# A two-layer hybrid decoder trunk on one core: attention values as weights with 512 moving columns, and part of VectorE's work moved to GpSimd

## The chip, the core and the metric

One core of a Trainium2 chip runs the whole computation in one launch. The metric is the device time of the launch in microseconds (us). Names of engines: TensorE (PE; its weight load is PEld), VectorE (DVE), ScalarE (ACT), GpSimd (POOL), SyncE (SP, which issues the DMAs).

## The reference

Batch 1, 512 tokens and 16 meta tokens in front (528 columns), width 2048, two layers, float32. Each layer is

```
xn = rms_norm(h);  proj = xn @ w_in
ya = rms_norm(HGRN2 recurrence, 4 heads of 128)
yb = sliding-window attention, 16 heads of 64, 2 key/value heads, window 128,
     meta tokens always visible, a sink per head:
     pr = exp(s - mx);  denom = sum(pr) + exp(sink - mx);  o = (pr / denom) @ v
yc = causal means over 2/4/8/16 tokens minus the token, a 128 x 128 map per group
h  = h + concat(ya * silu(ga), yb * silu(gb), yc * silu(gc)) @ w_out
```

The weights of a layer are 42 column chunks of w_in and 16 of w_out, each 2048 x 128.

## The kernel before

Everything is held transposed, channels on partitions and tokens on columns. The kernel is one loop over 116 **slots** (58 in each layer), and a slot is one 128-wide output chunk of a projection. A slot has 16 **ticks**; a tick is one block of 128 input channels. A number is split into a high part rounded to float32r and a low part, and a tick runs three products (high by high, low by high, high by low, L798) on 528 columns in two banks, or on 512 in one where the meta columns aren't needed in layer 1. The chunks' order is v, k, 8 q, 4 u (pooling), 4 gates, 3 for each of 4 HGRN heads, 12 gates, 16 outputs.

SP loads each chunk's weights (1 MB, three buffers) two slots ahead. During slot N, at ticks 2, 5, 8 and 11, ScalarE rounds a quarter of the next chunk's weights (w_hi, L422), and one tick later VectorE subtracts (w_low, L865). All other work is woven between the ticks by hand: each engine walks the same slots and ticks, and at each tick runs what a fixed table gives; an engine works in order and waits on semaphores.

Attention lies in slots 11 to 20. A **batch** is a query block b (0: the 16 meta tokens, 1 to 4: 128 tokens), one of two head groups j and a key/value head kv, so it has 4 heads: 20 batches in layer 0 and 16 in layer 1. A batch has four **jobs**, one for each head; `att_job` gives 5 jobs to every 8 ticks, so that a batch takes 6.4 ticks. At job 0 TensorE writes the scores of a head (L640, two products, banks 0 and 1 of ps_mix in turn) and VectorE adds the mask, takes the maximum and writes them to SBUF (L1063). The lags say how many jobs later the rest follows: 4 the exponent (ScalarE, with the sum), 6 transposes of a pair of heads into bank 2 (L654) and their copy to a_pt, 9 the 16 meta columns of four heads, packed by GpSimd (L408), transposed (L666) and copied (L1081), 11 the values (L683, L688) and the normalisation (L1089 to L1093), 13, once for two batches, the transposes of the outputs (L700) and their copy into y (L1101). Once for two batches the query columns are stacked as high and low (L537, L1246). In `values` the probabilities are the weights:

```
for i in range(4):
    for s in range(0 if b >= 2 else 1, 2):
        last = pe.matmul(o[:, DH * i:DH * i + DH], pts[:, i // 2, i % 2, s],
                         vb[:, b - 1 + s, DH * kv:DH * kv + DH], ...
```

that is 64 moving columns of float32, for each head and key block, behind one meta product of 256 columns. Slots 11 to 14 also hold VectorE's pooling sums, slots 15 to 18 and others a gate (three operations of 528 or 512 columns). From slot 21 on each HGRN head takes 48 ticks; its levels come every 3 ticks, and a level on TensorE (L724) waits for VectorE's update of h_k in the level before (L1151).

## Time and profile before

| | |
|---|---|
| median of 3 runs (lowest, highest) | 1631.59 us (1631.11, 1631.74) |
| profiled execution: device time, span | 1631.37 us, 1629.6 us |
| TensorE busy, granted clock | 99 per cent, 1.00 |
| VectorE, ScalarE, GpSimd busy | 56, 40, 1 per cent |
| attention, layer 0 and layer 1 | slots from 152.8 to 351.0 us and from 956.1 to 1144.4 us |

The profile is of one execution. The share of busy time of an engine is an average over stages; which engine a stage waits for is read from the waits and from windows of that stage.

### The profile page before, as it was taken

How to read it: one execution, taken by the hardware profiler on the slowest of the kernel's cores; microseconds unless marked ns; L12 is line 12 of the kernel's file. 1: busy time of each engine (PE TensorE's matmuls, PEld its weight loads, DVE VectorE, ACT ScalarE, POOL GpSimd, SP SyncE). 2: the span in 40 equal slices, each digit the busy share in tenths (PEclk: the TensorE clock that was granted, in tenths of full speed). 3: DMA queues.
4: the chain of work that ended last, by engine and by line, in shares of the span. 5: the costliest groups of instructions: out<-in, count | busy, mean ns of one | idle time of the engine just before them, and what ended most of it. 6: DMA issues, size and time to landing. Idle time of an engine off the chain costs nothing.

```text
span 1629.6 us, 27470 instructions
## 1 busy us (share of the span) xinstructions
PE 1609.7 (99%) x11174; PEld 1481.2 (91%) x11174; DVE 915.1 (56%) x1897; ACT 645.5 (40%) x1280; POOL 20.8 (1%) x78
## 2 busy tenths in 40 slices
PE   6999999999999999999999999999999999999999
PEld 6999999999999999999998899888999878888887
DVE  7777877645666554434335678774555664443231
ACT  7676455423223332323237774553223233232121
POOL 0000000000000000000000000000000000000000
PEclk9999999999999999999999999999999999999999
DMA  6222211112121222434342221111212212234441
GB/s 252 84 100 78 79 34 46 53 53 78 53 78 53 80 102 85 150 118 157 118 144 79 103 78 53 53 52 53 78 53 78 72 59 101 81 130 138 135 156 65
DMA packets 28013, 147.22 MB, mean 90 GB/s; under 512 B 3568, under 2 KB 3696, under 8 KB 12656
## 3 DMA queue, kind: packets, MB, share of 16 engines
q1 hardware_dynamic: 27888, 145.46, 25.5%
q8 instruction: 89, 1.46, 0.4%
q14 instruction: 36, 0.29, 0.1%
HBM read 136.86 MB, written 8.52 MB: 89 GB/s over the span
## 4 chain that ended last, share of the span: by engine, by line
PE 96%; DVE 2%; issue 1%; ACT 0%; DMA 0%; SPq 0%; DVEq 0%
PE ps_gemm L798 80%; PE ps_mix L688 3%; PE ps_mix L724 3%; PE ps_mix L640 2%; PE ps_mix L654 2%; PE ps_mix L683 1%; PE ps_gemm L616 1%; DVE rstd L883 1%; PE ps_mix L768 1%; PE ps_mix L770 0%; PE ps_mix L700 0%; PE ps_mix L757 0%; PE ps_mix L719 0%; DVE w_lo L865 0%; DMA w_stage<-in_w_in 0%
## 5 line engine op out<-in xcount | busy, mean ns | idle before, releaser
L798 PE MATMUL ps_gemm<-x_hi,w_hi 128*128 128x264 f32 (+1 forms) x2240 | 560.7, 315 | 12.4 <-DVE w_lo L865 10.2
L798 PE MATMUL ps_gemm<-x_hi,w_lo 128*128 128x264 f32 (+1 forms) x2240 | 542.3, 307 | 0.0
L798 PE MATMUL ps_gemm<-x_lo,w_hi 128*128 128x264 f32 (+1 forms) x2240 | 541.8, 307 | 0.0
L798 PEld LDWEIGHTS ps_gemm<-x_hi,w_hi 128*128 128x128 f32 x2240 | 363.5, 189 | 34.9 <-DVE w_lo L865 11.0
L798 PEld LDWEIGHTS ps_gemm<-x_hi,w_lo 128*128 128x128 f32 x2240 | 363.1, 189 | 19.3
L798 PEld LDWEIGHTS ps_gemm<-x_lo,w_hi 128*128 128x128 f32 x2240 | 362.5, 189 | 16.4
L865 DVE TENSOR_TENSOR w_lo<-w_stage,w_hi 128x512 fp32r<-128x512 f32 x464 | 305.5, 689 | 104.0 <-ACT w_hi L422 92.6
L422 ACT ACTIVATE w_hi<-w_stage 128x512 fp32r<-128x512 f32 x464 | 265.4, 618 | 169.5 <-DVE z L943 122.7
L798 PE MATMUL ps_gemm<-mixed_hi,w_lo 128*128 128x264 f32 (+1 forms) x768 | 205.3, 322 | 0.0
L798 PE MATMUL ps_gemm<-mixed_lo,w_hi 128*128 128x264 f32 (+1 forms) x768 | 205.0, 321 | 0.0
L798 PE MATMUL ps_gemm<-mixed_hi,w_hi 128*128 128x264 f32 (+1 forms) x768 | 203.8, 320 | 0.0
L943 DVE TENSOR_TENSOR z<-ps_gemm,res 128x528 f32<-128x528 f32 (+1 forms) x32 | 22.4, 700 | 215.9 <-PE ps_gemm L798 215.9
L798 PEld LDWEIGHTS ps_gemm<-mixed_hi,w_hi 128*128 128x128 f32 x768 | 128.1, 188 | 11.6
L798 PEld LDWEIGHTS ps_gemm<-mixed_hi,w_lo 128*128 128x128 f32 x768 | 127.7, 188 | 10.9
L798 PEld LDWEIGHTS ps_gemm<-mixed_lo,w_hi 128*128 128x128 f32 x768 | 126.9, 188 | 11.2
L955 DVE TENSOR_TENSOR z<-ps_gemm,rstd 128x528 f32<-128x528 f32 (+1 forms) x76 | 53.2, 700 | 143.4 <-PE ps_gemm L798 129.6
L476 ACT ACTIVATE ta<-z 128x528 f32<-128x528 f32 (+1 forms) x40 | 25.5, 638 | 186.0 <-DVE z L955 186.0
L567 ACT ACTIVATE a_pt<-ps_mix 128x512 f32<-128x512 f32 (+1 forms) x64 | 34.7, 542 | 123.7 <-PE ps_mix L654 123.6
L1063 DVE CUSTOM_DVE_ANT_0 a_p<-ps_mix,cst,prm_sb 128x272 f32<-128x272 f32 (+2 forms) x144 | 63.2, 439 | 28.3 <-PE ps_mix L640 22.8
L555 ACT ACTIVATE a_p<-a_p,att_stat 128x272 f32<-128x272 f32 (+2 forms) x144 | 66.3, 462 | 0.0
L428 ACT ACTIVATE x_hi<-z,prm_sb 128x528 fp32r<-128x528 f32 x16 | 11.8, 737 | 132.1 <-DVE z L943 132.1
L688 PEld LDWEIGHTS ps_mix<-a_v,a_pt 128*128 128x128 f32 x448 | 52.4, 191 | 10.6 <-issue 10.6
(169 smaller groups left out, 1407.4 us busy)
## 6 DMA issues: line engine op xcount, KB each, us to landing
w_stage<-in_w_in SPq DMA_DIRECT2D x83, 1024.0 KB, 4.8
w_stage<-in_w_out SPq DMA_DIRECT2D x32, 1024.0 KB, 5.2
x_in<-in_xT SPq DMA_DIRECT2D x4, 1056.0 KB, 9.9
res<-in_xT SPq DMA_DIRECT2D x16, 264.0 KB, 5.4
h1T<-z SPq DMA_DIRECT2D x16, 264.0 KB, 5.8
res<-h1T SPq DMA_DIRECT2D x16, 264.0 KB, 5.2
out<-z SPq DMA_DIRECT2D x16, 256.0 KB, 5.5
rope<-in_c_rope SPq DMA_DIRECT2D x2, 528.0 KB, 4.7
```

What stands on the lines that cost most here:

```text
L422: act.activation(wh[:, N % 2, 4 * q:4 * q + 4], wst[:, N % 3, 4 * q:4 * q + 4], ACT.Copy)\
L476: act.activation(ta_[:, cols], zz[:, cols], ACT.Tanh, scale=0.5).then_inc(s_th, 1)
L555: act.activation(pr[0:nq, Q % 2, i, band(b)], pr[0:nq, Q % 2, i, band(b)], ACT.Exp, bias=st_neg[0:nq, Q % 4, i:i + 1], accum_out=st_den[0: ...
L567: act.activation(pts[:, i // 2, :, first:2], M[:, 2].rearrange("p (i s q) -> p i s q", i=2, s=2)[:, :, first:2], ACT.Copy)\
L640: ins = pe.matmul(M[0:nq, J % 2, band(b)], qT, keys, start=k_part is kh, stop=k_part is kl)
L654: ins = pe.transpose(M[:, 2, c:c + P], pr[:, Q % 2, 2 * pair + i, key:key + P], eye)
L688: last = pe.matmul(o[:, DH * i:DH * i + DH], pts[:, i // 2, i % 2, s], vb[:, b - 1 + s, DH * kv:DH * kv + DH], start=False, stop=i == 3 an ...
L724: ins = pe.matmul(bank[0:P - s, 64 * b:64 * b + 64], hk[:, P * b:P * b + P - s], rhs, start=True, stop=True)
L798: ins = pe.matmul(g[:, bank, 0:size], ws, xs[:, k, c:c + size], start=tick == 0 and i == 0, stop=tick == TICKS - 1 and i == 2)
L865: dve.tensor_tensor(wl[:, N % 3, ks], wst[:, N % 3, ks], wh[:, N % 2, ks].bitcast(F32), ALU.subtract)\
L955: signal(dve.tensor_tensor(halves(dst, c0, w), src, halves(rstd, c0, w), ALU.mult), s_z)
L1063: signal(dve.tensor_tensor_reduce(pr[0:nq, Q % 2, i, band(b)], M[0:nq, J % 2, band(b)], mask, DH ** -0.5, sink, ALU.add, ALU.max, st_mx[0: ...
```

## The change

Values: the values of a key/value head become the weights (high half in 64 columns, low half in the other 64), and the transposed probabilities of four heads move, 512 columns in float32r, once as high and once as low part. The result is already transposed; rows of the high and the low value are added (ScalarE copies one half across, VectorE adds). Meta probabilities are split on GpSimd too, and spread to a block diagonal over the four heads by VectorE. The normalisation of each batch and the transposes of the outputs are gone: denominators are gathered, inverted and transposed once for a layer, written to DRAM, loaded back broadcast over 64 partitions, and multiplied into y in slots 23 and 25. Jobs, now called **cells**, take 1.0, 1.6 or 1.9 ticks after the query block. VectorE's order in a cell has the low halves and the sums ahead of the maximum. The low parts of the weights of chunks 12 to 20 are made by GpSimd. In the diff, unchanged helpers and declarations are left out.

```diff
-EXP_LAG, PAIR_LAG, META_LAG, VALUE_LAG, OUT_LAG = 4, 6, 9, 11, 13
-
-
-def att_job(n, tick):
-
-    at = (n - ATT_SLOT) * TICKS + tick - ATT_TICK
-    if at < 0 or (at and at * 5 // 8 == (at - 1) * 5 // 8):
-        return None
-    return at * 5 // 8
+EXP_LAG, PAIR_LAG, META_LAG, VALUE_LAG, OUT_LAG = 4, 6, 9, 11, 12
+RECIP_LAG, RECIP_T_LAG, RECIP_OUT_LAG = 14, 15, 16
+CELL_TICKS = {0: 1.0, 1: 1.6, 2: 1.9, 3: 1.9, 4: 1.9}
+LEAD_TICKS, TAIL_TICKS, TAIL_CELLS = 1.0, 1.2, 17
...
+RECIP_LOAD_SLOTS, RECIP_SLOTS, RECIP_TICK = (22, 24), (23, 25), 6
...
+def att_cells(layer):
+
+    jobs, t, at = ATT_B[layer], 0.0, {}
+    for c in range(ATT_LEAD + 4 * len(jobs) + TAIL_CELLS):
+        at[int(t)] = c
+        q = (c - ATT_LEAD) // 4
+        t += LEAD_TICKS if q < 0 else TAIL_TICKS if q >= len(jobs) else CELL_TICKS[jobs[q][0]]
+    return at
...
+WLO_POOL = range(ATT_SLOT + 1, 21)
+
+
+def low_on_pool(N):
+    return N % NC in WLO_POOL
...
-        pts, a1 = place("a_pt", [P, 2, 2, 2, P], F32, ml_at)
-        vm, a1 = place("a_vmeta", [P, 2, 4, DH], F32, a1)
-        on, a1 = place("a_on", [P, 4, 2, DH], F32, a1)
+        pth, a1 = place("a_pt_hi", [P, 2, 4, P], F32R, ml_at)
+        ptl, a1 = place("a_pt_lo", [P, 2, 4, P], F32R, a1)
...
+            def load_recips(layer, j):
+
+                blocks = len(ATT_B[layer]) // 4
+                all_ = rdD[0:16 * blocks].rearrange("(b j v i) q -> j v i b q", j=2, v=2, i=4)
+                for kv in range(2):
+                    rows = slice(64 * kv, 64 * kv + 64)
+                    for i in range(4):
+                        real = all_[j, kv, i, blocks - NBLK:].unsqueeze(0).broadcast_to([64, NBLK, P])
+                        sp.dma_start(rdb[rows, i, N_META:].rearrange("p (b q) -> p b q", b=NBLK), real)\
+                          .then_inc(s_rdi, 16)
+                        if blocks > NBLK:
+                            meta = all_[j, kv, i, 0, 0:N_META].unsqueeze(0).broadcast_to([64, N_META])
+                            sp.dma_start(rdb[rows, i, 0:N_META], meta).then_inc(s_rdi, 16)
...
-                    sp.wait_ge(s_avb, 2 * layer + 2)
-                    sp.wait_ge(s_avz, layer + 1)
-                    for i in range(4):
-                        sp.dma_start(vm[16 * i:16 * i + 16, :, i, :],
-                                     vb[0:N_META, 0, :].rearrange("p (v d) -> p v d", v=2)).then_inc(s_avm, 16)
+                    sp.wait_ge(s_avb, 4 * layer + 4)
+                    sp.wait_ge(s_avl, 4 * layer + 4)
+                    for i in range(8):
+                        sp.dma_start(vm[16 * i:16 * i + 16].bitcast(F32), vs[0:N_META, 0].bitcast(F32)).then_inc(s_avm, 16)
+                if n == RECIP_LOAD_SLOTS[0]:
+                    rows = 4 * len(ATT_B[layer])
+                    sp.wait_ge(s_rde, layer + 1)
+                    sp.dma_start(rdD[0:rows], rdt[0:rows]).then_inc(s_rdo, 16)
+                    sp.wait_ge(s_rdo, 16 * (layer + 1))
+                    load_recips(layer, 1)
+                if n == RECIP_LOAD_SLOTS[1]:
+                    sp.wait_ge(s_rdm, 8 * layer + 4)
+                    load_recips(layer, 0)
...
+            def w_low(N, q):
+
+                pool.wait_ge(s_whi, 4 * N + q + 1)
+                ks = slice(4 * q, 4 * q + 4)
+                pool.tensor_tensor(wl[:, N % 3, ks], wst[:, N % 3, ks], wh[:, N % 2, ks].bitcast(F32), ALU.subtract)\
+                    .then_inc(s_wlp, 1)
...
+                pool.tensor_copy(pmc[0:nq, Q % 2, 0, heads], src).then_inc(s_apc, 1)
+                pool.wait_ge(s_apc, 2 * Q + pair + 1)
+                pool.tensor_tensor(pmc[0:nq, Q % 2, 1, heads], src, pmc[0:nq, Q % 2, 0, heads].bitcast(F32),
+                                   ALU.subtract).then_inc(s_apm, 1)
...
+                        act.activation(pth[:, first:2, heads],
+                                       M[:, 2].rearrange("p (s i q) -> p s i q", s=2, i=2)[:, first:2], ACT.Copy)\
                            .then_inc(s_ape, 1)
...
+                        act.activation(ol[rows, 0:4 * nq], M[other, 3, 0:4 * nq], ACT.Copy).then_inc(s_aol, 1)
...
-                    pe.wait_ge(s_ape, no)
+                    pe.wait_ge(s_apl, no)
...
-                    pe.wait_ge(s_aoe, Q)
-                    pe.wait_ge(s_aod, Q // 2)
+                    pe.wait_ge(s_aod, Q)
                 if b:
-                    pe.wait_ge(s_ape, pairs_before(layer, q + 1))
+                    pe.wait_ge(s_apl, pairs_before(layer, q + 1))
                 if q == 0:
-                    pe.wait_ge(s_avm, 64 * (layer + 1))
-                o = M[0:nq, 3, 0:256]
-                last = pe.matmul(o, pmt[0:64, 0:nq], vm[0:64, kv].rearrange("p i d -> p (i d)"),
-                                 start=True, stop=b == 0)
+                    pe.wait_ge(s_avm, 128 * (layer + 1))
+                o = M[:, 3, 0:4 * nq]
+                last = pe.matmul(o, vm[:, kv], bd[:, :, 0:nq], start=True, stop=b == 0)
                 if b:
-                    for i in range(4):
-                        for s in range(0 if b >= 2 else 1, 2):
-                            last = pe.matmul(o[:, DH * i:DH * i + DH], pts[:, i // 2, i % 2, s],
-                                             vb[:, b - 1 + s, DH * kv:DH * kv + DH],
-                                             start=False, stop=i == 3 and s == 1)
+                    for s in range(0 if b >= 2 else 1, 2):
+                        for part in (pth, ptl):
+                            last = pe.matmul(o, vs[:, b - 1 + s, kv], part[:, s].rearrange("p i q -> p (i q)"),
+                                             start=False, stop=s == 1 and part is ptl)
                 last.then_inc(s_apv, 1)
 
-            def outputs_t(layer, q):
-
-                Q = ATT_Q0[layer] + q
-                b = ATT_B[layer][q][0]
-                nq = N_META if b == 0 else P
-                pe.wait_ge(s_aoe, Q + 1)
-                for i in range(4):
-                    ins = pe.transpose(M[:, 3, P * i:P * i + nq], on[0:nq, i].rearrange("p v d -> p (v d)"),
-                                       eye[0:nq, 0:nq])
-                ins.then_inc(s_aot, 1)
+            def recips_t(layer):
+
+                rows = 4 * len(ATT_B[layer])
+                pe.wait_ge(s_rdc, layer + 1)
+                pe.wait_ge(s_amx, 4 * (ATT_Q0[layer] + len(ATT_B[layer])))
+                pe.transpose(M[0:rows, 0, 0:P], den[:, 0:rows], eye).then_inc(s_rdt, 1)
...
+                        pe.wait_ge(s_wlp if pool_low else s_wlo, lows_before(N, pool_low) + tick // 4 + 1)
...
-                signal(dve.tensor_copy(pmt[0:64, 0:nq], M[0:64, 1, BAND:BAND + nq]), s_ame)
-
-            def att_normalise(layer, q):
+                signal(dve.tensor_tensor(bd[:, :, 0:nq], M[:, 1, BAND:BAND + nq].unsqueeze(1).broadcast_to([P, 4, nq]),
+                                         head_rows.unsqueeze(2).broadcast_to([P, 4, nq]), ALU.mult), s_ame)
...
+            def att_probs_low(layer, q, pair):
+                no = pairs_before(layer, q) + pair
+                first = 0 if ATT_B[layer][q][0] >= 2 else 1
+                heads = slice(2 * pair, 2 * pair + 2)
+                dve.wait_ge(s_ape, no + 1)
+                signal(dve.tensor_tensor(ptl[:, first:2, heads],
+                                         M[:, 2].rearrange("p (s i q) -> p s i q", s=2, i=2)[:, first:2],
+                                         pth[:, first:2, heads].bitcast(F32), ALU.subtract), s_apl)
+
+            def att_out(layer, q):
+
                 Q = ATT_Q0[layer] + q
                 b, j, kv = ATT_B[layer][q]
                 nq = N_META if b == 0 else P
+                rows = slice(64 * kv, 64 * kv + 64)
                 dve.wait_ge(s_aes, Q + 1)
                 dve.wait_ge(s_aex, 4 * Q + 4)
-                link(dve.tensor_tensor(st_rd[0:nq, Q % 4], st_den[0:nq, Q % 4], st_es[0:nq, Q % 4], ALU.add))
-                link(dve.reciprocal(st_rd[0:nq, Q % 4], st_rd[0:nq, Q % 4]))
-                dve.wait_ge(s_apv, Q + 1)
-                rd = st_rd[0:nq, Q % 4].unsqueeze(2).broadcast_to([nq, 4, DH])
-                signal(dve.tensor_tensor(on[0:nq, :, kv], M[0:nq, 3, 0:256]
-                                  .rearrange("p (i d) -> p i d", i=4), rd, ALU.mult), s_aoe)
-
-            def att_out(layer, q):
-                Q = ATT_Q0[layer] + q
-                b, j, kv = ATT_B[layer][q]
-                nq = N_META if b == 0 else P
-                dve.wait_ge(s_aot, Q // 2 + 1)
-                signal(dve.tensor_copy(y[:, 4 + 4 * j:8 + 4 * j, blk(b)],
-                                M[:, 3].rearrange("p (i q) -> p i q", i=4)[:, :, 0:nq]), s_aod)
+                link(dve.tensor_tensor(den[0:nq, 4 * q:4 * q + 4], st_den[0:nq, Q % 4], st_es[0:nq, Q % 4], ALU.add))
+                dve.wait_ge(s_aol, Q + 1)
+                signal(dve.tensor_tensor(y[rows, 4 + 4 * j:8 + 4 * j, blk(b)],
+                                         M[rows, 3, 0:4 * nq].rearrange("p (i q) -> p i q", i=4),
+                                         ol[rows, 0:4 * nq].rearrange("p (i q) -> p i q", i=4), ALU.add), s_aod)
+
+            def att_recips(layer):
+                signal(dve.reciprocal(den[:], den[:]), s_rdc)
...
+            def att_apply_recips(layer, j):
+
+                c = slice(0 if layer == 0 else N_META, T)
+                dve.wait_ge(s_rdi, recip_loads(layer, 2 - j))
+                for i in range(4):
+                    m = 4 + 4 * j + i
+                    signal(dve.tensor_tensor(y[:, m, c], y[:, m, c], rdb[:, i, c], ALU.mult), s_rdm)
...
-                    if tick - 1 in HI_TICKS and N + 1 < NTOT:
+                    if tick - 1 in HI_TICKS and N + 1 < NTOT and not low_on_pool(N + 1):
...
+                    at = att_at(layer, n, tick, PAIR_LAG + 1)
+                    if at and at[1] % 2 == 1 and ATT_B[layer][at[0]][0]:
+                        att_probs_low(layer, at[0], at[1] // 2)
+                    at = att_at(layer, n, tick, OUT_LAG + 1)
+                    if at and at[1] == 0:
+                        att_out(layer, at[0])
                     at = att_at(layer, n, tick, META_LAG)
                     if at and at[1] == 0:
                         att_meta_out(layer, n, tick, at[0])
                     at = att_at(layer, n, tick, 0)
                     if at:
                         att_mask_max(layer, *at)
-                    at = att_at(layer, n, tick, VALUE_LAG)
-                    if at and at[1] == 0:
-                        att_normalise(layer, at[0])
-                    at = att_at(layer, n, tick, OUT_LAG)
-                    if at and at[1] == 0 and ATT_B[layer][at[0]][2] == 1:
-                        att_out(layer, at[0])
+                    last = (len(ATT_B[layer]) - 1, 0)
+                    if att_at(layer, n, tick, RECIP_LAG) == last:
+                        att_recips(layer)
+                    if att_at(layer, n, tick, RECIP_OUT_LAG) == last:
+                        att_recips_out(layer)
+                    if n in RECIP_SLOTS and tick == RECIP_TICK:
+                        att_apply_recips(layer, 1 - RECIP_SLOTS.index(n))
+                    if n == 2 and tick == 2:
+                        att_v_low(layer)
```

## Rows read from the trace of the kernel before

**Rows 1.** The page, part 1: busy time, share of the span, instructions

```profile
PE 1609.7 (99%) x11174; PEld 1481.2 (91%) x11174; DVE 915.1 (56%) x1897; ACT 645.5 (40%) x1280; POOL 20.8 (1%) x78
```

**Rows 2.** Waits of TensorE, largest and smallest of five: total, times, longest (us)

```profile
PE ps_gemm L798 <- DVE w_lo L865: 10.2, 3, 9.1
...
PE ps_gemm L798 <- DVE x_lo L872: 0.9, 3, 0.3
```

**Rows 3.** Windows of slots 14 and 16 of layer 0, 14 and 15 of layer 1

```profile
core 0: us, PE busy (x) PEld busy (x) DVE busy (x) ACT busy (x) POOL busy (x), PEclk, DMA share, GB/s
199.80:220.40 20.60, 20.60 (x164) 19.45 (x163) 17.33 (x50) 8.90 (x31) 1.44 (x5) 1.00 0.14 52
243.10:265.70 22.60, 22.60 (x184) 21.63 (x183) 16.91 (x46) 13.49 (x39) 1.06 (x5) 1.00 0.15 51
999.60:1021.80 22.20, 22.20 (x169) 20.57 (x168) 17.94 (x53) 10.30 (x34) 1.42 (x5) 1.00 0.13 49
1021.80:1044.80 23.00, 23.00 (x140) 19.57 (x140) 18.63 (x50) 10.99 (x32) 1.36 (x5) 1.00 0.14 47
```

**Rows 4.** The chain of work by line, 152 to 352 us (layer 0)

```profile
by line: PE ps_gemm L798 60.9%; PE ps_mix L688 13.6%; PE ps_mix L640 8.2%; PE ps_mix L654 6.3%; PE ps_mix L683 6.1%; PE ps_mix L700 2.1%; PE ps_gemm L616 1.8%; PE ps_mix L666 1.1%
```

**Rows 5.** The chain of work by line, 956 to 1145 us (layer 1)

```profile
by line: PE ps_gemm L798 61.0%; PE ps_mix L688 14.4%; PE ps_mix L640 7.9%; PE ps_mix L654 6.5%; PE ps_mix L683 5.3%; PE ps_gemm L616 2.1%; PE ps_mix L700 1.8%; PE ps_mix L666 0.9%
```

**Rows 6.** The chain in order of time: start, us; 264-column and 512-column chunks

```profile
49.79 11.74 PE ps_gemm L798 x96
...
869.83 11.11 PE ps_gemm L798 x48
```

**Rows 7.** Timeline of TensorE, one values group: start, busy us

```profile
247.09 0.29 PE L640 MATMUL ps_mix<-a_k_lo,a_q_stack 128*128 128x272 f32 x1
247.31 0.70 PE L683 MATMUL ps_mix<-a_vmeta,a_pmt 64*128 64x256 f32 x2
247.94 2.00 PE L688 MATMUL ps_mix<-a_v,a_pt 128*128 128x64 f32 x16
249.77 0.50 PE L654 MATMUL ps_mix<-cst,a_p 128*128 128x128 f32 x3
```

**Rows 8.** VectorE's groups by shape: busy us, mean ns, idle before

```profile
L865 DVE TENSOR_TENSOR w_lo<-w_stage,w_hi 128x512 fp32r<-128x512 f32 x464 | 305.5, 689 | 104.0 <-ACT w_hi L422 92.6 <-DVE h_att_tail L1125 1.6 <-DVE att_stat L1063 0.2
L1063 DVE CUSTOM_DVE_ANT_0 a_p<-ps_mix,cst,prm_sb 128x272 f32<-128x272 f32 x96 | 47.9, 499 | 19.1 <-PE ps_mix L640 15.7 <-DVE att_stat L1063 1.0 <-DVE ta L1010 0.4
...
L1246 DVE TENSOR_TENSOR a_q_stack<-y,a_q_stack 64x512 fp32r<-64x512 f32 x32 | 22.0, 687 | 1.1
L1093 DVE TENSOR_TENSOR a_on<-ps_mix,att_stat 128x256 f32<-128x256 f32 x32 | 13.6, 424 | 28.3 <-PE ps_mix L688 28.1
...
L1081 DVE COPY a_pmt<-ps_mix 64x128 f32<-64x128 f32 x32 | 9.0, 282 | 9.3 <-PE ps_mix L640 7.1 <-PE ps_mix L666 1.7
...
L1089 DVE TENSOR_TENSOR att_stat<-att_stat 128x4 f32<-128x4 f32 x32 | 5.2, 161 | 1.0
```

**Rows 9.** GpSimd's two kinds; timeline of a copy beside VectorE

```profile
L408 POOL COPY a_pmeta<-a_p x72: 200/211/699, 166.9 to 1119.9; 128x32 f32<-128x32 f32 x64, 16x32 f32<-16x32 f32 x8
L398 POOL MEMSET a_vmeta<- x2: 528/530/531, 33.9 to 837.8; 128x512 f32 x2
...
274.65 0.69 DVE L865 TENSOR_TENSOR w_lo<-w_stage,w_hi 128x512 fp32r<-128x512 f32 x1
274.86 0.55 POOL L408 COPY a_pmeta<-a_p 128x32 f32<-128x32 f32 x1 [2.33 <-ACT a_p L555]
```

**Rows 10.** Timeline of one HGRN level in slot 25 of layer 0

```profile
424.84 0.44 DVE L1135 COPY_PREDICATED h_att<-level_mask,ps_mix 96x256 f32<-96x256 uint8 x1 [0.55 <-PE ps_mix L724]
...
425.98 0.42 DVE L1151 TENSOR_TENSOR h_k<-h_k,h_tot 128x256 f32<-128x256 f32 x1
...
426.99 0.68 PE L724 MATMUL ps_mix<-h_qp,h_k 128*64 128x64 f32 x8
```

**Rows 11.** DMA: SP's issue time (ns) and a weight load's landing

```profile
L366 SPq DMA_DIRECT2D a_vmeta<-a_v x8: 592/594/732, 47.1 to 869.3; - x8
...
w_stage<-in_w_in SPq DMA_DIRECT2D x83, 1024.0 KB, 4.8
```

145 lines of the change are left out of this document (96 added, 49 removed).

## The prediction

> **What bounds the kernel now.** I read the page first, for the share of each engine: the reader is to see TensorE busy for all of the span, VectorE for a bit over half, GpSimd for almost nothing [rows 1]. Then the waits of TensorE, to learn whether "busy" means that nothing holds it up: there are five entries, the largest 10.2 us and the smallest 0.9 us, together 15.3 us, and asked for the two attention stretches (152 to 352 us and 956 to 1145 us) the same view has none [rows 2]. So TensorE sets the time, every instruction taken from it there shortens the kernel, and every wait put there lengthens it. Third, the windows of four slots in these stretches, because a total of VectorE hides where it is full: it is busy 17.33 of 20.6 us, 16.91 of 22.6, 17.94 of 22.2 and 18.63 of 23.0, that is 84, 75, 81 and 81 per cent, with a granted clock of 1.00, the higher level of 2.4 GHz [rows 3]. That is the reserve which the change draws on. Last, the chain of work split by line inside the two stretches, which says what each kind of attention matmul costs in elapsed time and not in overlapping busy time [rows 4, 5].
>
> **TensorE, removed.** In layer 0 (200 us) the chain gives L688 (probabilities by values) 13.6 per cent, L683 (meta values) 6.1 and L700 (transposes of outputs) 2.1, so 27.2 + 12.2 + 4.2 = 43.6 us [rows 4]. In layer 1 (189 us) it gives 14.4, 5.3 and 1.8 per cent, so 27.2 + 10.0 + 3.4 = 40.6 us [rows 5]. All three lines go: 84.2 us. As a check by one batch: the two L683 start at 247.31, the sixteen L688 at 247.94 and the next group at 249.77, which is 0.63 + 1.83 = 2.46 us [rows 7]; 16 records for 8 matmuls in the code show that each float32 product is run as two.
>
> **TensorE, added.** A batch becomes one meta product and two products per key block (high and low probabilities), all float32r with 512 moving columns: 5 for each of 24 batches with two key blocks, 3 for each of 8 with one, so 144, and 4 with 64 columns. The price is that of the same kind of matmul in layer 1: 48 in 11.11 us, 0.231 us each [rows 6]. 144 x 0.231 = 33.3 us. The four small ones and the two transposes of the denominators take at most 0.12 us each by the 264-column row (96 in 11.74 us) [rows 6], 0.7 us. Together 34.0 us. Scores, the transposes of probabilities and of the meta part keep their counts. Net: 84.2 - 34.0 = 50.2 us less. A large stationary block with few columns is replaced by few wide products, so a price below 0.231 has no reason; at the two-record price of float32 (0.46 us) the added part would be 67.3 us and the net 16.9 us, an end that I exclude, since both operands are declared float32r, and the scores ahead of the group in the timeline, with such operands, take one record each [rows 7].
>
> **VectorE, slot by slot.** In the gate slot from 243.1 us, the change takes away four w_low of 0.69 us (2.8), 2.5 normalisations of 0.42 with a small operation of 0.16 (1.5), 2.5 meta copies of 0.28 (0.7) and 1.25 output copies priced as the other 512-column operations at 0.69 (0.9): 5.9 us [rows 8]. Cells of 1.9 ticks let 16 / 7.6 = 2.1 batches into a slot and not 2.5, which takes 0.4 of the other work of a batch (four maxima of 0.50 and their reads, small operations, one stacking of 0.69: about 3.5 us), 1.4 us. It adds for each batch two low halves, one spread meta block and one sum, four operations of 0.69 us: 2.1 x 2.76 = 5.8 us [rows 8]. So 16.9 - 5.9 - 1.4 + 5.8 = 15.4 us. TensorE's slot shrinks at the same time. It is 22.6 us, of which 11.74 a bare chunk [rows 6], so 10.9 us for 2.5 batches, 4.35 each; a batch now costs 4.35 - 2.46 - 0.21 (7.6 us of L700 over 36 batches) + 5 x 0.231 = 2.84 us, and the slot 11.74 + 2.1 x 2.84 = 17.7 us. VectorE is then full to 87 per cent. The same steps for the slot from 1021.8 us give 18.63 - 5.9 - 1.4 + 5.8 = 17.1 us against 11.1 + 2.1 x 3.25 = 17.9 us, 96 per cent; the pooling slots before it come out near 95. The cover that was 4 to 6 us a slot is 1 to 2.
>
> **GpSimd and the shared port.** 72 w_low move to GpSimd, and its meta copies are followed by a subtraction each. No row shows such a subtraction of 512 columns on GpSimd. From below stands its memset of the same size, 0.53 us; from above its copy of 32 columns in 0.21 us, scaled by 16 to 3.4 us [rows 9]. I take their geometric mean, 1.3 us; four a slot are 5.4 of 17.7 us, so GpSimd itself is never late: each is asked for at ticks 3 to 12 of one slot and needed in the next. But the two engines get in each other's way. The copy at 274.86 takes 0.55 us in place of 0.21, and it lies under the w_low of VectorE from 274.65 to about 275.3, which has two SBUF inputs [rows 9]. The Trainium skill has this as a rule ("SBUF — State Buffer", SBUF: two separate sides): a VectorE instruction with two SBUF inputs and a GpSimd instruction hold the shared ports exclusively and the other one blocks. By that rule, the trace agrees. In the change GpSimd's instructions are the long ones, and VectorE's wait. The Trainium skill ("GPSIMD Engine Reference", 4.1 Engine selection) also speaks against the move: elementwise work belongs on VectorE, GpSimd being about 2x slower with two inputs; its 3.1 table (4497 ns for 2048 columns) gives an estimate of 1.1 us for ours, with which the sum below would be about 2 us smaller. In my sum, some 7 instructions of VectorE a slot have two SBUF inputs (4 stackings, 3 of the gate); each meets a running w_low with probability 5.4 / 17.7 = 0.3 and waits half of it, 0.67 us: 1.4 us a slot. VectorE is then at 95 per cent in ordinary slots and at 100 to 104 in the fullest.
>
> **What stalls follow.** TensorE's scores use two banks in turn, so VectorE may be about one cell (2.2 us) behind. The tight place is the cell in which a pair of batches is stacked (2 x 0.69), summed, spread and maximised (0.69 + 0.69 + 0.50): 3.3 us, then the low half of the next cell, 0.69, for which the values product of the cell after it waits. That is 4.0 us and small operations within two cells of 4.4; the gate's 1.4 us in the same stretch makes TensorE wait about 1 us. I take 2 us in each of the four fullest slots (two a layer) and 0.5 us in each of ten others: 13 us, with 0 and 34 us as ends (none, and 2 us in each of 17).
>
> **Denominators.** They are applied at tick 6 of slots 23 and 25, four products of 528 columns, about 0.71 + 0.03 us each, 3.0 us. In slot 23 no matmul of the HGRN head waits then. In slot 25 they stand ahead of a level of the second head: VectorE idled 0.55 us before its mask at 424.84, ended the level at 426.40, and TensorE used it at 426.99, 0.59 us later [rows 10]. So 3.0 - 0.55 - 0.59 = 1.8 us of wait in each layer, 3.6 us. What hides the loads: 17 issues of SP at 0.59 us are 10 us, the transfer of 1 MB 4.8 us by the weights' row, more in rows of 512 bytes [rows 11], against at least 22 ticks, 16 us, until VectorE asks; the next weights are issued at the next slot, which SP reaches before that. If that cover is gone, VectorE waits and all w_low behind it. The split of the values in slot 2 adds about 2 us on VectorE where it idles.
>
> **Sum.** The profiled execution took 1631.4 us, span 1629.6, the median of the runs is 0.2 us above it. 1631.4 - 50.2 + 3.6 + 13 = 1597.8; I say 1598 us, 2 per cent faster.
>
> **Rivals.** *No stalls in attention* (VectorE keeps up, GpSimd's instructions fall into gaps): 1631.4 - 50.2 + 0 to 4 = 1581 to 1586 us. For it: no wait exists at 84 per cent today [rows 2, 3]. Against: 96 per cent. *VectorE becomes the bound*: 17 slots with 2 to 3 us each, 34 to 50 us, so 1619 to 1635 us. For it: the fullest slots are at 100 and above with the port. Against: most are not. *Slower, by the port alone*: if a w_low on GpSimd takes d us, VectorE's delay in a slot is 7 x (4d / 17.7) x d / 2 = 0.79 d squared; 2 us of it are covered, and the gain of 47 us over 18 slots is used up at 2.6 us more, so from d = 2.4 us. At d = 3.4 it is 9.1 us, 7.1 uncovered in 18 slots, 128 us: 1713 us. *Late denominators*: each of four waits at about 10 us with TensorE behind it, about 1630 us, no change.
>
> **Chances.** The forecast (1586 to 1611) 0.60; no stalls 0.22; VectorE the bound 0.10, of which 0.02 ends within 0.2 per cent and 0.01 above; slower by the port 0.04; late denominators 0.04, half of it faster, the rest split between same and slower. Measurement of this kernel tells 0.2 per cent, 3.3 us, from no change. Faster 0.91, same 0.03, slower 0.06. The range takes in the no-stall case down to 1582 and the milder part of the bound VectorE up to 1618.
>
> **What would show it.** Right: L688 and L683 replaced by 512-column records 0.23 us apart; VectorE above 85 per cent in slots 13 to 19; new waits of TensorE on the low halves or the maximum, of 1 to 2 us, 13 us in all; two waits of 1.8 us on h_k. Wrong: two records for each product, w_low on GpSimd beyond 2 us, waits on the broadcasts, or no new waits in attention.

## The result, and the profile after

The changed kernel takes 1625.6 us, the median of six runs (1625.0 to 1627.3), against 1631.55 us for the kernel before in the same series (1631.1 to 1631.7). The ratio is 0.9966, 95 per cent interval 0.9953 to 0.9978. The profiled execution took 1625.5 us, with a span of 1623.7. The direction was forecast and the size was not: 6 us in place of 33, outside the range of 1582 to 1618.

First the page, part 1 (busy time, share of the span, instructions), the answer to [rows 1]:

```profile
PE 1575.7 (97%) x10732; PEld 1447.9 (89%) x10732; DVE 954.0 (59%) x1864; ACT 668.2 (41%) x1320; POOL 141.4 (9%) x220
```

TensorE is busy for 34 us less, and its share fell too: a part of what was taken from it came back as waits, and a part as time at a lower clock (experiment 1), which counts as busy. The waits are in the next view, the waits of TensorE in the changed kernel (total, times, longest, us), where [rows 2] had five small entries and none in attention:

```profile
PE ps_mix L772 <- DVE a_pt_lo L1186: 11.6, 15, 1.4
PE ps_mix L730 <- DVE att_stat L1149: 10.3, 10, 1.8
PE ps_gemm L883 <- DVE w_lo L950: 9.8, 3, 8.7
PE ps_mix L808 <- DVE h_k L1269: 5.0, 5, 2.0
```

The third is the start-up wait that was there before. The first two are new: the meta product of a values group waits for the low probabilities, and scores wait until VectorE has read the bank that they write. Both have VectorE behind them. The fourth holds the two waits for the denominators.

The removal on TensorE worked as forecast. This is the changed kernel's timeline of one values group, to be laid beside [rows 7]:

```profile
289.75 0.40 PE L772 MATMUL ps_mix<-a_pmeta_t,a_vmeta 128*128 128x512 f32 x1
289.98 0.39 PE L776 MATMUL ps_mix<-a_pt_hi,a_v 128*128 128x512 f32 x1
290.21 0.40 PE L776 MATMUL ps_mix<-a_pt_lo,a_v 128*128 128x512 f32 x1
290.45 0.40 PE L776 MATMUL ps_mix<-a_pt_hi,a_v 128*128 128x512 f32 x1
290.68 0.40 PE L776 MATMUL ps_mix<-a_pt_lo,a_v 128*128 128x512 f32 x1
290.92 0.60 PE L744 MATMUL ps_mix<-cst,a_p 128*128 128x128 f32 x4
```

Each product is one record, 0.23 us after the last one, and the group takes 290.92 - 289.75 = 1.17 us where it took 2.46.

The windows of four slots say what VectorE has left. (The slots from 999.6 and 1021.8 us that the section of rows and the prediction call 14 and 15 of layer 1 are 13 and 14; the same two are shown here. In the same way the stretch from 956.1 to 1144.4 us is slots 10 to 19 of layer 1; its slots 11 to 20 run from 967.9 to 1156.2.)

```profile
core 0: us, PE busy (x) PEld busy (x) DVE busy (x) ACT busy (x) POOL busy (x), PEclk, DMA share, GB/s
206.80:227.00 20.20, 17.44 (x132) 16.36 (x131) 17.64 (x42) 10.14 (x30) 9.20 (x12) 1.00 0.15 54
248.70:267.80 19.10, 18.18 (x139) 17.20 (x139) 16.84 (x37) 12.43 (x32) 7.37 (x12) 1.00 0.15 50
999.60:1019.20 19.60, 17.38 (x130) 16.28 (x129) 16.37 (x40) 10.74 (x32) 9.16 (x12) 1.00 0.17 56
1019.20:1043.10 23.90, 20.97 (x109) 16.94 (x108) 21.31 (x46) 11.84 (x31) 8.98 (x14) 1.00 0.17 51
```

VectorE is busy for 87, 88, 84 and 89 per cent, and yet TensorE, which was busy to the last hundredth in [rows 3], is idle for 0.9 to 2.9 us in each.

The table gives each stage's elapsed time, from VectorE's first read of one chunk's result to that of another, in the profiled executions. "Forecast" is before less 50.2 us in attention, without the forecast waits. The three columns on the right are experiments told below. Sums are of the rounded rows.

| us | before | changed | forecast, no waits | port freed | all three cures | port freed, two cures |
|---|---|---|---|---|---|---|
| attention, layer 0 (slots 11 to 20) | 198.2 | 187.8 | | 180.9 | 183.6 | 179.0 |
| attention, layer 1 | 188.2 | 183.7 | | 173.3 | 175.1 | 171.7 |
| attention, sum | 386.4 | 371.5 | 336.2 | 354.2 | 358.7 | 350.7 |
| above the forecast without waits | | 35.3 | 0 | 18.0 | 22.5 | 14.5 |
| TensorE idle in both attention stretches | 0.0 | 25.0 | | 11.5 | 15.1 | 8.6 |
| slot 25, both layers | 30.1 | 37.0 | 30.1 | 37.0 | 30.1 | 30.1 |

Attention gave 14.9 us, slot 25 took 6.9 back, all else 2.1: 14.9 - 6.9 - 2.1 = 5.9, the measured difference. The idle row is the length of the two stretches less TensorE's busy time in them. It is smaller than the excess over the forecast because a stretch at the lower clock counts as busy, and so does the modelled end of the matmul in front of each wait.

**Where VectorE's time went.** VectorE's groups by shape, in the changed kernel (busy us, mean ns, idle before):

```profile
L1186 DVE TENSOR_TENSOR a_pt_lo<-ps_mix,a_pt_hi 128x512 fp32r<-128x512 f32 x48 | 33.2, 692 | 20.2 <-ACT a_pt_hi L646 19.1
L1364 DVE TENSOR_TENSOR a_q_stack<-y,a_q_stack 64x512 fp32r<-64x512 f32 x32 | 27.0, 845 | 1.1
L1123 DVE SCALAR_TENSOR_TENSOR z<-z,y 128x528 f32<-128x528 f32 x16 | 13.3, 829 | 0.6
L1153 DVE TENSOR_SCALAR att_stat<-att_stat 128x4 f32<-128x4 f32 x32 | 11.7, 365 | 3.8 <-DVE att_stat L1149 0.5
```

The stacking took 687 ns before [rows 8] and takes 845; the new low half, which has one operand in PSUM, takes 692 and is not touched. Experiment 2 shows that the cause is GpSimd. Its new subtraction:

```profile
L460 POOL TENSOR_TENSOR w_lo<-w_stage,w_hi 128x512 fp32r<-128x512 f32 x72 | 97.1, 1354 | 869.6 <-ACT w_hi L497 869.3
```

### The profile page after: what moved, and what is told of

Its sections match the earlier page's. It is cut to its first block, busy times and chain, and to the rows that moved or that the text cites. A ratio compares the mean times of both kernels' runs of the same rounds, so it can differ in the third digit from the quotient of the medians.

```text
span 1623.7 us, 26845 instructions
## 1 busy us (share of the span) xinstructions
PE 1575.7 (97%) x10732; PEld 1447.9 (89%) x10732; DVE 954.0 (59%) x1864; ACT 668.2 (41%) x1320; POOL 141.4 (9%) x220
## 4 chain that ended last, share of the span: by engine, by line
PE 85%; DVE 11%; issue 2%; ACT 2%; DMA 0%; DVEq 0%; SPq 0%
PE ps_gemm L883 74%; PE ps_mix L808 3%; PE ps_mix L776 1%; PE ps_gemm L705 1%; DVE a_pt_lo L1186 1%; PE ps_mix L730 1%; DVE a_q_stack L1364 1%; PE ps_mix L744 1%; DVE a_pmeta_t L1167 1%; DVE y L1200 1%; PE ps_mix L772 1%; DVE z L1041 1%; DVE tb L1096 1%; DVE rstd L968 1%; PE ps_mix L852 1%
## 5 line engine op out<-in xcount | busy, mean ns | idle before, releaser
L883 PE MATMUL ps_gemm<-x_hi,w_hi 128*128 128x264 f32 (+1 forms) x2240 | 562.9, 316 | 11.6 <-DVE w_lo L950 9.8
L950 DVE TENSOR_TENSOR w_lo<-w_stage,w_hi 128x512 fp32r<-128x512 f32 x392 | 256.3, 689 | 74.6 <-ACT w_hi L497 64.9
L460 POOL TENSOR_TENSOR w_lo<-w_stage,w_hi 128x512 fp32r<-128x512 f32 x72 | 97.1, 1354 | 869.6 <-ACT w_hi L497 869.3
L883 PEld LDWEIGHTS ps_gemm<-mixed_hi,w_hi 128*128 128x128 f32 x768 | 127.8, 188 | 11.6
L883 PEld LDWEIGHTS ps_gemm<-mixed_hi,w_lo 128*128 128x128 f32 x768 | 127.5, 188 | 10.9
L646 ACT ACTIVATE a_pt_hi<-ps_mix 128x512 fp32r<-128x512 f32 (+1 forms) x64 | 34.9, 545 | 96.4 <-PE ps_mix L744 95.9
L1149 DVE CUSTOM_DVE_ANT_0 a_p<-ps_mix,cst,prm_sb 128x272 f32<-128x272 f32 (+2 forms) x144 | 63.4, 441 | 18.6 <-PE ps_mix L730 14.1
```

The lines of the kernel that those rows point to most:

```text
L460: pool.tensor_tensor(wl[:, N % 3, ks], wst[:, N % 3, ks], wh[:, N % 2, ks].bitcast(F32), ALU.subtract)\
L646: act.activation(pth[:, first:2, heads], M[:, 2].rearrange("p (s i q) -> p s i q", s=2, i=2)[:, first:2], ACT.Copy)\
L883: ins = pe.matmul(g[:, bank, 0:size], ws, xs[:, k, c:c + size], start=tick == 0 and i == 0, stop=tick == TICKS - 1 and i == 2)
L950: dve.tensor_tensor(wl[:, N % 3, ks], wst[:, N % 3, ks], wh[:, N % 2, ks].bitcast(F32), ALU.subtract)\
L1149: signal(dve.tensor_tensor_reduce(pr[0:nq, Q % 2, i, band(b)], M[0:nq, J % 2, band(b)], mask, DH ** -0.5, sink, ALU.add, ALU.max, st_mx[0: ...
```

## The experiments

All times are medians, each with its ratio to the kernel before on the same chip and the 95 per cent interval.

**1. The denominators' second half one slot later.** In slot 26 no level of a head waits for VectorE at that tick.

```diff
-RECIP_LOAD_SLOTS, RECIP_SLOTS, RECIP_TICK = (22, 24), (23, 25), 6
+RECIP_LOAD_SLOTS, RECIP_SLOTS, RECIP_TICK = (22, 24), (23, 26), 6
```

> The second half of the denominators is multiplied in at slot 26, where the HGRN head has no level waiting, and not at slot 25. Theory A (the wait on h_k and the clock that falls to its lower level behind it): the wait of 2.0 us and some 1.5 us at the lower clock go in each layer, so 7 us less than the changed kernel, about 1618.5 us, slots 25 back to 15.3 and 14.8 us, and no stretch at the lower clock after 400 us except one in layer 1's attention. Theory B (the clock falls for another reason): only 4 us less, and the lower clock stays near 420 and 1226 us.

Measured: 1620.3 us (1618.0 to 1621.3), 0.9929 [0.9915, 0.9944]. Both waits and both stretches at the lower clock behind them are gone, and slot 25 is back at 15.3 and 14.8 us, as theory A said. Slot 25 had lost 3.4 and 3.5 us, though the wait was 2. The timeline and the windows of the changed kernel say why:

```profile
414.27 2.92 DVE L1220 TENSOR_TENSOR y<-y,a_rden 128x528 f32<-128x528 f32 x4
...
418.93 0.65 PE L808 MATMUL ps_mix<-h_qp,h_k 128*64 128x64 f32 x8 [1.81 <-DVE h_k L1269]
```

```profile
407.40:426.20 18.80, 16.99 (x136) 16.65 (x135) 12.28 (x27) 3.33 (x6) 0.00 (x0) 0.91 0.17 57
...
419.50:423.00 3.50, 3.50 (x20) 3.50 (x19) 2.21 (x6) 0.00 (x0) 0.00 (x0) 0.58 0.02 5
```

Behind the wait TensorE, busy almost without a gap, runs for about 3.4 us at a granted clock near 0.5 (the third column from the right; 0.58 over this window), the lower of its two levels, 1.2 GHz. That costs about 1.6 us more. The profiled changed kernel has four such stretches (from 38, 420, 1075 and 1226 us), the kernel before none until its last 0.2 us. The gain is 5.3 us and not 6.9, as other stretches come and go from one execution to the next; this version's own profile has one of 6.8 us at 176 and one of 3.4 us at 1074 us, both in attention.

**2. The port freed.** GpSimd writes the same tile at the same points but reads nothing for it. The kernel leaves out the low part of these weights.

```diff
-                pool.tensor_tensor(wl[:, N % 3, ks], wst[:, N % 3, ks], wh[:, N % 2, ks].bitcast(F32), ALU.subtract)\
+                pool.memset(wl[:, N % 3, ks].bitcast(F32), 0.0)\
```

> GpSimd's 72 low parts of the weights become memsets to zero of the same tiles (the low product of the weights of chunks 12 to 20 is left out of the result): GpSimd reads no SBUF there and is busy 0.53 us and not 1.35. VectorE's instructions stay as they are. Theory P (the shared ports delay VectorE and cause the waits in attention): VectorE's stacking goes from 0.83 back to 0.69 us, its gate product from 1.19 to 0.71, and of some 31 us of waits in the two attention stretches over 20 go, so about 1605 us. Theory B (the burst of VectorE's own work in the cell where a pair of batches is stacked): the ports' delays go, but the waits behind the stacking stay, 5 to 10 us less, about 1618 us.

Measured: 1607.5 us (1604.9 to 1608.1), 0.9850 [0.9835, 0.9865], 18.1 us below the changed kernel. The page's first part and VectorE's groups of this version:

```profile
PE 1570.1 (98%) x10732; PEld 1444.5 (90%) x10732; DVE 929.2 (58%) x1864; ACT 668.3 (42%) x1320; POOL 80.4 (5%) x220
```

```profile
L1186 DVE TENSOR_TENSOR a_pt_lo<-ps_mix,a_pt_hi 128x512 fp32r<-128x512 f32 x48 | 33.2, 691 | 21.7 <-ACT a_pt_hi L646 20.8
L1364 DVE TENSOR_TENSOR a_q_stack<-y,a_q_stack 64x512 fp32r<-64x512 f32 x32 | 22.0, 686 | 1.1
...
L1153 DVE TENSOR_SCALAR att_stat<-att_stat 128x4 f32<-128x4 f32 x32 | 6.1, 191 | 3.8 <-DVE att_stat L1149 0.5
```

VectorE does the same 1864 instructions in 929.2 us that took 954.0. Those 24.8 us are delay and no work. Set side by side, the groups of the two kernels name it: 5.0 us on the stackings of 512 columns, 2.0 on the four small ones, 5.6 on an operation of four columns (L1153), 2.9 on the gate's L1123, and the rest mostly on pooling sums. One cell shows it in both kernels. First the changed one, VectorE, GpSimd and the scores:

```profile
270.55 0.71 DVE L1123 SCALAR_TENSOR_TENSOR z<-z,y 128x528 f32<-128x528 f32 x1
...
271.62 1.31 POOL L460 TENSOR_TENSOR w_lo<-w_stage,w_hi 128x512 fp32r<-128x512 f32 x1
...
271.92 1.04 DVE L1153 TENSOR_SCALAR att_stat<-att_stat 128x4 f32<-128x4 f32 x1
...
275.20 2.39 DVE L1364 TENSOR_TENSOR a_q_stack<-y,a_q_stack 64x512 fp32r<-64x512 f32 x2
275.52 1.52 POOL L460 TENSOR_TENSOR w_lo<-w_stage,w_hi 128x512 fp32r<-128x512 f32 x1 [2.59 <-ACT w_hi L497]
...
277.82 0.68 DVE L1200 TENSOR_TENSOR y<-ps_mix,a_out_lo 64x512 f32<-64x512 f32 x1
...
278.54 0.69 DVE L1167 TENSOR_TENSOR a_pmeta_t<-ps_mix,cst 128x512 fp32r<-128x512 f32 x1
...
279.26 0.50 DVE L1149 CUSTOM_DVE_ANT_0 a_p<-ps_mix,cst,prm_sb 128x272 f32<-128x272 f32 x1
...
279.83 0.39 PE L730 MATMUL ps_mix<-a_k_hi,a_q_stack 128*128 128x272 f32 x1 [1.42 <-DVE att_stat L1149]
```

Then the same sequence with the port freed:

```profile
265.53 0.71 DVE L1123 SCALAR_TENSOR_TENSOR z<-z,y 128x528 f32<-128x528 f32 x1
...
266.89 0.24 DVE L1153 TENSOR_SCALAR att_stat<-att_stat 128x4 f32<-128x4 f32 x1
...
269.37 1.41 DVE L1364 TENSOR_TENSOR a_q_stack<-y,a_q_stack 64x512 fp32r<-64x512 f32 x2
...
272.46 0.50 DVE L1149 CUSTOM_DVE_ANT_0 a_p<-ps_mix,cst,prm_sb 128x272 f32<-128x272 f32 x1
...
273.22 0.29 PE L730 MATMUL ps_mix<-a_k_hi,a_q_stack 128*128 128x272 f32 x1
```

From L1123 to the maximum it is 6.93 us freed and 8.71 us in the changed kernel. The difference, 1.78, is 0.80 on L1153, which ended when GpSimd's 1.31 us did, plus 0.98 on the two stackings. The scores behind it wait 1.42 us in the one and nothing in the other. The operations that follow the stackings (L1200, L1167, L1149, each with an operand in PSUM) take their normal time beside GpSimd's next subtraction. The Trainium skill has a rule for this ("SBUF — State Buffer", SBUF: two separate sides): a GpSimd instruction that reads SBUF, and a VectorE instruction with two SBUF inputs or in a 2-port mode, hold the shared pair for a whole instruction, and the other blocks. By that rule, the trace agrees. What the prediction's count of seven had left out is the small L1153 with its single input, and the pooling sums.

The memset also takes GpSimd's busy time from 141 to 80 us, so GpSimd being late would be a rival cause. No wait of TensorE in the changed kernel stands on GpSimd, and experiment 7, which makes GpSimd busier, gains all the same.

**3. The two stackings in cells 3 and 7.** They stood together in cell 1, ahead of the sum, the spread and the maximum.

```diff
-                if i == 0 and kv == 0:
-                    pe.wait_ge(s_ql, 2 * MM + 2)
+                if i == 0:
+                    pe.wait_ge(s_ql, 2 * MM + kv + 1)
...
-                    m = att_pair_at(layer, n, tick, 1)
+                    for kv, lag in ((0, 3), (1, 7)):
+                        m = att_pair_at(layer, n, tick, lag)
```

> VectorE stacks the two halves of a pair of batches in two cells, 3 and 7 cells after the pair's first, which hold little else, and not both in the cell that also has sum, spread block and maximum. The amount of work and GpSimd's part are the same. Theory B (burst): the waits of the scores on the maximum (0.7 to 1.8 us, about ten a layer) mostly go, 10 to 18 us less than the changed kernel, 1608 to 1616 us. Theory P (ports): nothing moves but the place of the collisions, within 3 us of 1625.6.

Measured: 1622.1 us (1620.8 to 1624.4), 0.9942 [0.9926, 0.9959]. Its waits:

```profile
PE ps_mix L772 <- DVE a_pt_lo L1186: 10.2, 13, 1.4
PE ps_mix L730 <- DVE a_q_stack L1365: 7.2, 6, 2.0
...
PE ps_mix L730 <- DVE att_stat L1149: 2.0, 4, 0.8
```

The wait for the maximum falls from 10.3 to 2.0, so the burst of two stackings has a part in it. How large a part this run does not show: cell 3 is too late for the scores, which now wait 7.2 us for the stack itself, and a wait there can stand in place of one for the maximum. Attention takes 371.4 us in all, as in the changed kernel, with two stretches at the lower clock in it (at 182 and 974 us) against one. Theory B's 10 to 18 us did not come. Of the profiled execution's gain, 2.3 us, slot 25 gives 3.0 (34.0 us against 37.0), as this profile has the waits there without the fall of the clock; that is no effect of the edit.

**4. The low parts back on VectorE**

```diff
-WLO_POOL = range(ATT_SLOT + 1, 21)
+WLO_POOL = range(0)
```

> All low parts of the weights are made by VectorE again; GpSimd keeps the meta part alone. Theory B and load: 2.8 us more work a slot against about 1.2 us of port delays gone, VectorE goes from 85 to about 95 per cent in slots 11 to 18, and TensorE waits 10 to 30 us more: 1636 to 1656 us. Theory P: the ports cost more than the work, so 1626 us or less.

Measured: 1638.0 us (1634.3 to 1641.7), 1.0038 [1.0026, 1.0051], slower than before. VectorE's 72 subtractions cost it more than the port's 24.8 us did: it is busy 973.6 us, TensorE waits 19.4 us at L772 and 11.9 at L730, and attention takes 388.6 us. That is the expectation's first theory (1636 to 1656 us). The profiled execution has ten stretches at the lower clock before its end, against four in the changed kernel, so some 10 of the 16 us between these two executions are the price of the clock behind the longer waits. The move to GpSimd is worth 12.4 us as it stands. The other edits, without it, lose 6.5 us against the kernel before.

**5. The maximum first in a cell**

```diff
-                    at = att_at(layer, n, tick, PAIR_LAG + 1)
-                    if at and at[1] % 2 == 1 and ATT_B[layer][at[0]][0]:
-                        att_probs_low(layer, at[0], at[1] // 2)
-                    at = att_at(layer, n, tick, OUT_LAG + 1)
-                    if at and at[1] == 0:
-                        att_out(layer, at[0])
                     at = att_at(layer, n, tick, META_LAG)
                     if at and at[1] == 0:
                         att_meta_out(layer, n, tick, at[0])
                     at = att_at(layer, n, tick, 0)
                     if at:
                         att_mask_max(layer, *at)
+                    at = att_at(layer, n, tick, PAIR_LAG + 1)
...
```

> In a cell VectorE takes spread block and masked maximum first, then the low half and the sum, the other way round than in the changed kernel. Theory B (what comes late in the full cell decides): the waits of the scores on the maximum (10.3 us named, some 17 in starts) shrink to under half, the waits of the values on the low halves grow by as much, net within 5 us of 1625.6. If order alone were the fault: 10 us or more faster.

Measured: 1656.6 us (1654.5 to 1658.0), 1.0149 [1.0132, 1.0166]. Its waits:

```profile
PE ps_mix L772 <- DVE a_pt_lo L1186: 41.1, 30, 3.2
...
PE ps_mix L730 <- DVE att_stat L1149: 2.8, 6, 0.9
```

The two waits share VectorE's order. To serve one first moves the loss to the other and makes it larger: the wait for the maximum shrinks by 7.5 us, that for the low halves grows by 29.5, where the expectation had the two balance within 5 us. The order of the change is right, by 31 us.

**6. Stackings in cells 1 and 7, with the quiet slot.** Edits 1 and 3 with lags (1, 7).

> The denominators' second half in slot 26 as in the quiet-slot run, and only the second half of the stacking moved (7 cells after the pair's first), the first left where it was. Theory: moving the first half made scores wait on it (7.2 us); without that, 3.5 + 7 us are gained by the stacking beside 5 by the slot: 1610 to 1615 us, and no wait on a_q_stack over 0.6 us. Rival (the burst only moves its waits to the values): 1617 to 1621 us.

Measured: 1615.5 us (1613.9 to 1615.7), 0.9899 [0.9884, 0.9914], 4.8 us below experiment 1. Waits for the maximum fall from 10.4 to 5.9 us, those for the stack stay at 1.3, those for the low halves hardly move (11.6 to 10.9). With the wait for the stack the same as before, this is the cleaner evidence for the burst: taking it apart removes 4.5 of the 10.4 us. The time lies at the upper end of the theory's 1610 to 1615, and its longest wait on the stack is 0.7 us, not 0.6.

**7. GpSimd's subtraction in four pieces** (TensorE's count of the pieces that it waits for is multiplied by four to match)

```diff
-                ks = slice(4 * q, 4 * q + 4)
-                pool.tensor_tensor(wl[:, N % 3, ks], wst[:, N % 3, ks], wh[:, N % 2, ks].bitcast(F32), ALU.subtract)\
-                    .then_inc(s_wlp, 1)
+                for k in range(4 * q, 4 * q + 4):
+                    pool.tensor_tensor(wl[:, N % 3, k], wst[:, N % 3, k], wh[:, N % 2, k].bitcast(F32), ALU.subtract)\
+                        .then_inc(s_wlp, 1)
```

> GpSimd makes each low part in four instructions of 128 columns, each 0.4 to 0.5 us, and not in one of 1.3 us; everything else as in the changed kernel. Theory P, the ports are held for a whole instruction: the longest delay of a VectorE instruction falls from about 1.0 to 0.4 us, the 24.8 us of added VectorE time fall by a third or more, and 5 to 10 us are gained, 1616 to 1621 us. Rival (the delay follows GpSimd's total busy time, which grows by about half): VectorE's added time stays or grows, 1625 us or more.

Measured: 1613.4 us (1612.6 to 1614.6), 0.9888 [0.9874, 0.9903], 12.2 us below the changed kernel. GpSimd's group and the page's first part of this version:

```profile
L460 POOL TENSOR_TENSOR w_lo<-w_stage,w_hi 128x128 fp32r<-128x128 f32 x288 | 136.9, 507 | 854.7 <-ACT w_hi L497 854.6
```

```profile
PE 1570.3 (97%) x10732; PEld 1443.6 (90%) x10732; DVE 942.2 (58%) x1864; ACT 668.2 (41%) x1320; POOL 176.6 (11%) x436
```

GpSimd is busier by 40 us on its subtractions, 136.9 against 97.1, and VectorE's delay is half, 942.2 - 929.2 = 13.0 us. So at this size what hurts is the length of one instruction of GpSimd, not how much it does. Attention takes 360.3 us, 11.2 less than in the changed kernel; 1.7 of them are a stretch at the lower clock that did not come.

**8. A slower pace in layer 1**

```diff
-        t += LEAD_TICKS if q < 0 else TAIL_TICKS if q >= len(jobs) else CELL_TICKS[jobs[q][0]]
+        t += LEAD_TICKS if q < 0 else TAIL_TICKS if q >= len(jobs) else CELL_TICKS[jobs[q][0]] * (1.0 if layer == 0 else 1.12)
```

> Cells of layer 1 take 1.12 times as many ticks, so that its 16 batches end at slot 20.8 and not 19.9; layer 0 is as it was. Theory (density: VectorE at 85 per cent in bursts): the same work over a slot more, the waits of layer 1's attention fall from 17 to about 9 us, 1617 us. Theory P alone: the collisions a batch stay the same, less than 3 us gained.

Measured: 1622.8 us (1619.4 to 1624.2), 0.9942 [0.9927, 0.9957]. Attention of layer 1 takes 179.3 us against 183.7, between the theory's 8 us and the rival's 3. Some 1.7 us of it are the changed kernel's stretch at the lower clock at 1075 us, and 1.4 us are lost again in layer 0, where nothing was changed but this profile has such a stretch at 223 us; 2.8 us is little more than the spread of the runs. With twelve per cent fewer batches in a slot TensorE is still idle for 10.8 us in layer 1's attention, against 12.7. VectorE's average load is then a minor part.

**9 to 11. The cures together, smaller pieces, and the floor.** First all three (quiet slot, cells 1 and 7, four pieces):

> The version the runs so far point to: GpSimd's low parts of the weights in four instructions of 128 columns each, the second half of the denominators applied in slot 26, the two stackings in cells 1 and 7. Theory (GpSimd's long instructions hold the port against VectorE, and VectorE's burst in a stacking cell turns that delay into waits of TensorE): the parts remove partly the same waits. Alone the pieces gave 12.2 us, the slot 5.3 us and the later stacking 4.8 us beyond the slot; if they were independent the time would be 1603 us, with overlap I expect 1606 us (1602 to 1610), fast by 1.6 per cent against the kernel before. Rival (the waits have one cause, so that one cure takes all that can be had): no better than the pieces with the quiet slot, 1608 us or more.

Measured: 1606.2 us (1605.5 to 1607.6), 0.9846 [0.9832, 0.9861], 19.4 us below the changed kernel and 25.2 below the kernel before. The theory's 1606 is met. Alone the cures gave 5.3, 4.8 and 12.2, together 22.3, so they overlap by 3. Then the same with eight pieces (an inner loop over two halves of 64 columns):

> As the version with all three parts, but each low part on GpSimd in eight instructions of 64 columns. Theory (the port is held for one instruction at a time): the mean delay that VectorE meets is about the length of one instruction, so halving it again from 0.51 to some 0.3 to 0.4 us each takes VectorE's busy time from 942 to about 938 us and the device time 0 to 4 us lower than with four pieces. Rival (VectorE is delayed by how busy GpSimd is, and each piece has a fixed cost): GpSimd's busy time grows from 137 to 180 us or more and the kernel gets slower than with four pieces by 2 us or more.

Measured: 1605.7 us (1605.2 to 1605.8), 0.9841 [0.9827, 0.9856]. Neither expectation holds in full. The subtractions keep GpSimd busy for 184.3 us at 356 ns each, as the rival said, without the loss that it gave; the time is within the theory's 0 to 4 us, but VectorE's busy time falls only to 942.4 from 943.6, not to 938. Shorter pieces may meet VectorE more often, and at 0.36 us against 0.50 there is little left to win; no run separates the two. The rule of experiment 7, that VectorE's delay follows the length of one instruction, ends here. Last, the port freed as in experiment 2 with quiet slot and cells 1 and 7:

> As the version with the quiet slot and the stackings in cells 1 and 7, but GpSimd's subtraction replaced by a memset of the same tile (the low part of these weights is left out, as zeros), so that nothing of GpSimd reads SBUF. Theory: with the port free 15 us of waits were left in attention, all from the burst of the stacking cell; spreading it takes 3 to 8 us of them, and the quiet slot 5: 1597 us (1593 to 1600). Rival (what is left at a free port is VectorE's average load, which moving the stacking does not change): only the slot's 5 us, 1602 us.

Its expectation says that nothing of GpSimd reads SBUF; the small copies of the meta probabilities still do. Measured: 1597.9 us (1597.7 to 1598.2), 0.9794 [0.9778, 0.9810], the theory's number and not the rival's 1602. Its waits:

```profile
PE ps_mix L772 <- DVE a_pt_lo L1186: 6.9, 12, 1.0
...
PE ps_mix L808 <- DVE h_k L1269: 1.2, 3, 0.6
...
PE ps_mix L730 <- DVE att_stat L1149: 0.4, 1, 0.4
```

Against the first of these three versions the port still costs 8.3 us, even in pieces; VectorE is busy for 929.6 us against 943.6.

## Why the prediction was wrong

By its steps:

- **TensorE, 50.2 us: right.** One record per product, 0.23 us each, a group in 1.17 us. In the version with the fewest waits attention is 14.5 us above this sum, with 26 waits and 8.6 us of visible idle time in it. Counted from start to start, against the usual distance of the same pair of matmuls, what follows these waits comes late by about 12 us; so the sum is right to some 3 us.
- **VectorE's load: right in the gate slot, low in the fullest.** Forecast for the gate slot from 243.1 us (now from 248.7): 15.4 us and 1.4 of port, 16.8; measured 16.84. TensorE's slot without waits: forecast 17.7, and 17.9 with the port freed. In the slot of layer 1 now from 1019.2 us both counts were low: VectorE 18.5 against 21.3 (19.3 with the port freed), TensorE 17.9 against 20.5 busy with the port freed. It also holds four pooling products (1.1 us), and 54 chunk products lie between its edges where the count had 48.
- **GpSimd, 1.3 us: right** (1.26 to 1.31 undisturbed, mean 1354 ns). The Trainium skill's table gave an estimate of 1.1 ("GPSIMD Engine Reference", 3.1 Elementwise); the measurement decides for the higher value. That 1.3 came out is in part luck: it was the geometric mean of bounds of 0.53 and 3.4.
- **The port's delay, 1.4 us in each of 18 slots, 25 us: right** in sum, 24.8, and by luck: the count inside it was wrong. It had four stackings and three gate operations a slot. There are 32 stackings of 512 columns in the 18 slots, 1.8 a slot; all stackings together were delayed by 7.0 us and the gate's L1123 by 2.9. The other half fell on L1153 (5.6) and mostly on pooling sums, which the count did not have.
- **What stalls follow, 13 us: wrong, and this step failed.** It took VectorE's reserve of a slot, 1 to 2 us, as cover for the port's delay, and so had 2 us of stall in each of four slots and 0.5 in ten. The measured excess in attention is 35.3 us, 2 us in each of 18 slots. With the port freed 18.0 are left. If the 13 are taken to be for the burst alone (they had a small part for the port in them), 17.3 of the 22.3 us that were missed are the port's delay. Seven tenths of that delay passed on to TensorE, 17.3 of 24.8 us, of which 1.7 are the stretch at the lower clock at 1075 us. The reserve of a slot is no cover, because TensorE does not wait for a slot's work but for that of two cells. The runs bear this out: experiment 6 leaves a slot's work as it is and moves one stacking away from the full cell, for 4.8 us less, while experiment 8 thins out the slot's work and gains little. There the prediction had itself counted 4.0 us against 4.4, that is almost no reserve. The stackings and L1153 lie in just those cells. The other 5.0 us are what is left with the port free, under-sized.
- **Denominators, 3.6 us: the wait right, the price wrong.** The wait is 1.8 to 2.0 us in each layer, as worked out; the fall of TensorE's clock behind it makes it 6.9 us, 3.3 more. No wait stands on the broadcasts.
- **The rest, nothing: off by 2.1 us,** of which 1.6 stand in slots 33 to 57 of layer 0 and 0.5 ahead of attention, where the low clock at 38 us lies.

The sum of the misses: 22.3 + 3.3 + 2.1 = 27.7, and 1597.8 + 27.7 = 1625.5.

Of the rivals, "VectorE becomes the bound" (17 slots with 2 to 3 us, 1619 to 1635) is what came, in size: 35 us over 18 slots. It had 0.10. Its reason holds in part: VectorE is 84 to 89 per cent busy, not full, and a slower pace helps little; it is late in single cells. "No stalls" is refuted by the waits. "Slower by the port" had the right mechanism, with its price at 1.3 us per instruction; its cover of 2 us a slot was the same error. "Late denominators" did not occur.

Open: why the clock falls behind some waits of 1 to 2 us and not behind others like them (a wait of 2.0 us at 38 us is followed by one in the changed kernel and by none in the version with all three cures), which spreads the changed kernel's runs over 2.3 us where those of before lie within 0.6; and 0.065 us in each of the 25 slots 33 to 57 of layer 0 (11.745 us against 11.68), found in every version of the changed kernel and without a wait in the trace. The spread meta block on ScalarE in place of VectorE wasn't tried.

## What to carry to other kernels

Judge an engine's reserve in the stretch in which its consumer really waits, here two cells of 2.2 us, and not in the slot around it; a delay that falls into a stretch without reserve is paid for the greater part (here 17 of 25 us), even with 15 per cent idle beside it. When elementwise work with SBUF operands goes to GpSimd beside a busy VectorE, cut it into short instructions: it costs GpSimd 40 per cent more and gave 12 us here. And work that is in no hurry goes where nobody waits behind it: a wait of 2 us cost 3.5 here.
